# A two-layer hybrid encoder step on eight cores: the gMLP mixing in halves, the last head pair in a new order, three open output tiles in the down projections, and bf16 copies moved to ScalarE

## The edit

Seven edits:

- The mixing goes tile by tile; in each tile first the 128-position products of both groups (the two halves of the partitions), then both 64-position products. `mix_mm` counts both halves.
- The 16 sums of the token norm stand one by one behind each product group of steps 0 to 3 (`one_sum`); each waits for all eight squares. ScalarE's root and VectorE's reciprocal of that norm stand later in their programs.
- ScalarE calls Gelu on one column after the square root of the v norm, ahead of the u tiles.
- In the last pair TensorE makes the scores of the second head group ahead of the turns, and the second piece of wo ahead of the weighing; VectorE's `attended_low` goes between the two maxima, a weight split goes behind them; ScalarE's third exponential goes ahead of a copy.
- `DOWN_FIRST` is 3: three output tiles are opened before the first third part. It holds for both down projections, and with it the order of the weight units.
- The parts of output tile 0 wait for the low parts of the activations tile by tile, and for the bf16 copies ahead of the bf16 products.
- In `LateNorm` and `TokenNorm` ScalarE makes the bf16 copy, behind the square.

```diff
-DOWN_FIRST = 2
+DOWN_FIRST = 3
@@ attention_pe
                 wo_pe(pe, 0, range(PAIRS - 1))
+                scores_pe(pe, 2 * p + 1)
             turn_pe(pe, 4 * p)
...
             turn_pe(pe, 4 * p + 1)
-            scores_pe(pe, 2 * p + 1)
             if more:
+                scores_pe(pe, 2 * p + 1)
                 proj_pe(pe, p + 1, 2)
-            weigh_pe(pe, 2 * p)
-            if not more:
+            else:
                 pe.wait_ge(max_done, ITEMS - 1)
                 wo_pe(pe, 1, range(PAIRS - 1))
+            weigh_pe(pe, 2 * p)
@@ attention_act
             else:
-                splits.up_to(U_WO + 3)
+                exponentials(act, 4 * p + 2)
             copy_turned(act, 4 * p + 1)
             if more:
                 splits.up_to(U_KQ + 2 * p + 5)
+                exponentials(act, 4 * p + 2)
             else:
                 splits.up_to(U_WO + 3)
-            exponentials(act, 4 * p + 2)
             exponentials(act, 4 * p + 3)
@@ attention_dve
             maxima(dve, 4 * p)
+            if not more:
+                attended_low(dve, p - 1)
             maxima(dve, 4 * p + 1)
-            if p:
+            if p and more:
                 attended_low(dve, p - 1)
...
-            else:
-                splits.up_to(U_WO + 3)
             maxima(dve, 4 * p + 2)
             maxima(dve, 4 * p + 3)
+            if not more:
+                splits.up_to(U_WO + 3)
@@ split_product
         for i, t in enumerate(tiles):
+            if parts_from is not None:
+                pe.wait_ge(act_lo, parts_from + t + 1)
             pe.matmul(out[:, :2 * n], w[i][0], hl(t), start=first and i == 0, stop=False, skip_group_check=True)
+        if parts_from is not None:
+            pe.wait_ge(act_bf, parts_from + tiles[-1] + 1)
@@ Norm.act_beside, Norm.act_after, TokenNorm.act_beside
+                self.late.brief_act(act, d)
@@ LateNorm
+        def brief_act(self, act, d):
+            g = self.gain * KT + d
+            act.activation(self.b[:, d, :], self.x[:, d, :], ACT.Copy, scale=gains[:, g:g + 1]).then_inc(n_b, 1)
+
         def dve_beside(self, dve, d):
-            self.brief(dve, d)
             if d:
                 self.low(dve, d - 1)
@@ TokenNorm
+        def one_sum(self, pe, q):
             pe.wait_ge(n_sq, self.at + KT)
-            for i, (c0, rows) in enumerate(TOKENS):
-                for d in range(KT):
-                    mm = pe.matmul(psum[:rows, NORM_BANK, 2 * i:2 * i + 2], normed[:, d, c0:c0 + rows], ones[:, :2],
-                                   start=d == 0, stop=d == KT - 1)
-            mm.then_inc(n_sum, KT)
+            i, d = divmod(q, KT)
+            c0, rows = TOKENS[i]
+            mm = pe.matmul(psum[:rows, NORM_BANK, 2 * i:2 * i + 2], normed[:, d, c0:c0 + rows], ones[:, :2],
+                           start=d == 0, stop=d == KT - 1)
+            if q == 2 * KT - 1:
+                mm.then_inc(n_sum, KT)
@@ Ffn.pe
-                if d == 0:
-                    pe.wait_ge(act_lo, self.at + hi)
-                    pe.wait_ge(act_bf, self.at + hi)
                 split_product(...
-                              part == 0, part == len(DOWN_PARTS) - 1).then_inc(unit_used, 1)
+                              part == 0, part == len(DOWN_PARTS) - 1, self.at if d == 0 else None)\
+                    .then_inc(unit_used, 1)
@@ gmlp_pe
-            mm.then_inc(unit_used, 1)
-            if k == 0:
-                norm_v.sums(pe)
+                    if i == 1 and half == 1:
+                        mm.then_inc(unit_used, 1)
+                    if k < 4:
+                        norm_v.one_sum(pe, 4 * k + 2 * i + half)
...
-            for grp in range(2 * lo, 2 * hi):
-                d, h = divmod(grp, 2)
-                out = psum[HD * h:HD * (h + 1), 5 + i, N1 * (d - lo):N1 * (d - lo + 1)]
-                cols = slice(grp * CK, (grp + 1) * CK)
-                pe.matmul(out, v[:, 0, cols], mix[:, 0, grp, :], start=True, stop=False)
-                mm = pe.matmul(out, v[:CK, 1, cols], mix[:CK, 1, grp, :], start=False, stop=True)
-            mm.then_inc(mix_mm, 1)
+            for d in range(lo, hi):
+                for part, rows in ((0, P), (1, CK)):
+                    for h in range(2):
+                        grp = 2 * d + h
+                        mm = pe.matmul(psum[HD * h:HD * (h + 1), 5 + i, N1 * (d - lo):N1 * (d - lo + 1)],
+                                       v[:rows, part, grp * CK:(grp + 1) * CK], mix[:rows, part, grp, :],
+                                       start=part == 0, stop=part == 1)
+                        if d == hi - 1 and part == 1:
+                            mm.then_inc(mix_mm, 1)
@@ gmlp_act (norm_v.root moved behind the two copies of x_tok; gmlp_dve: norm_v.invert behind norm_u's low parts)
+        act.activation(warm[:, :], ones[:, :1], ACT.Gelu)
```

More of the change, by code:

```diff
@@ L852, in attention_dve, with split_product @@
         attended_low(dve, PAIRS - 1)
-    def split_product(pe, out, n, w, tiles, hl, b, first, last):
+    def split_product(pe, out, n, w, tiles, hl, b, first, last, parts_from=None):
         for i, t in enumerate(tiles):
+            if parts_from is not None:
+                pe.wait_ge(act_lo, parts_from + t + 1)
             pe.matmul(out[:, :2 * n], w[i][0], hl(t), start=first and i == 0, stop=False, skip_group_check=True)
+        if parts_from is not None:
+            pe.wait_ge(act_bf, parts_from + tiles[-1] + 1)
         for i, t in enumerate(tiles):
@@ L951, in act_beside @@
             self.squares(act, d)
+            if self.late:
+                self.late.brief_act(act, d)
         def act_after(self, act):
@@ L957, in act_after @@
                 self.late.high(act, KT - 1)
+                self.late.brief_act(act, KT - 1)
             self.root(act)
@@ L1010, in squares @@
             act.activation(normed[:, d, :], self.x[:, d, :], ACT.Square).then_inc(n_sq, 1)
-        def sums(self, pe, tiles=range(KT)):
+        def one_sum(self, pe, q):
             pe.wait_ge(n_sq, self.at + KT)
-            for i, (c0, rows) in enumerate(TOKENS):
-                for d in range(KT):
-                    mm = pe.matmul(psum[:rows, NORM_BANK, 2 * i:2 * i + 2], normed[:, d, c0:c0 + rows], ones[:, :2],
-                                   start=d == 0, stop=d == KT - 1)
-            mm.then_inc(n_sum, KT)
+            i, d = divmod(q, KT)
[4 more added lines that the diff above has]
+                mm.then_inc(n_sum, KT)
         def root(self, act):
@@ L1041, in act_beside @@
             self.squares(act, d)
+            self.brief_act(act, d)
         def act_after(self, act):
@@ L1329, in gmlp_act @@
         splits.up_to(ahead(U_GV + 1))
-        norm_v.root(act)
         for i, (c0, rows) in enumerate(TOKENS):
@@ L1335, in gmlp_act @@
                 .then_inc(xt_copied, 1)
+        norm_v.root(act)
         splits.up_to(ahead(U_GV + 4))
@@ L1373, in gmlp_dve @@
     def gmlp_dve(dve, splits, norm_v, norm_u, norm_out):
-        splits.up_to(ahead(U_GV + 1))
-        norm_v.invert(dve)
         splits.up_to(ahead(U_GV + 4))
@@ L1383, in gmlp_dve @@
             norm_u.low(dve, d)
+        norm_v.invert(dve)
         splits.up_to(ahead(U_GV + 5))
@@ L1407, in gmlp_dve @@
             splits.up_to(U_GO + min(2 * i + 1, GO_EARLY))
-            dve.wait_ge(mix_mm, i + 1)
+            dve.wait_ge(mix_mm, 2 * (i + 1))
             dve.tensor_tensor(mix_bias[:, lo:hi, :], psum[:, 5 + i, :N1 * (hi - lo)].rearrange("p (d n) -> p d n", n=N1),
```

## The computation

```python
for i in range(DEPTH):                               # DEPTH = 2
    hp = rms_norm(xp, ln_mix[i])
    if i % 2 == 0:                                   # 16 heads of 64 over a band of 9 chunks of 64 keys
        op = band_attn_prompt(hp, w_qkv, rel_bias, w_o)
    else:                                            # gMLP on blocks of 128 positions
        u, v = split(gelu(hp @ w_in)); v = rms_norm(v, v_gain)
        ws = where(chunk_causal_mask(128), w_s, 0)   # one 128 x 128 matrix for each of 16 groups
        mixed = einsum('gpq,bnqgd->bnpgd', ws, vb) + b_s
        op = (u * mixed) @ w_out
    xp = xp + op
    hp = rms_norm(xp, ln_ffn[i])
    a = hp @ w_up                                    # 1024 -> 5632
    c = conv_b + sum(full[:, j:j + T] * conv_w[j] for j in range(3))
    xp = xp + (silu(c_gate) * c_val) @ w_down        # 2816 -> 1024
y = rms_norm(xp, ln_final)
```

## Baseline

| | |
|---|---|
| median of 3 runs | 643.69 us (643.62 to 644.45) |
| profiled execution | 643.94 us |
| its spans, core by core | 636.9, 641.0, 637.5, 637.0, 642.0, 636.9, 641.3, 636.8 us |
| granted TensorE clock, mean of core 4 | 0.960 |
| busy on core 4: TensorE, its weight loads, VectorE, ScalarE | 596.4, 495.4, 480.0, 392.5 us |

### Its profile

One profiled execution on the slowest core, in us unless ns is written; L12 is line 12 of the kernel. 1 busy time (PEld: TensorE's weight loads), 2 busy tenths in 40 slices (PEclk: granted clock), 3 DMA queues, 4 the chain that ended last, 5 costly groups with the idle time before them and its releaser, 6 DMA issues.

```text
span 642.0 us, 12001 instructions; the slowest of 8 cores (636.8 to 642.0 us)
## 1 busy us (share of the span) xinstructions
PE 596.4 (93%) x4448; PEld 495.4 (77%) x4448; DVE 480.0 (75%) x1028; ACT 392.5 (61%) x814; POOL 40.1 (6%) x85
## 2 busy tenths in 40 slices
PE   5999989999999887799999969999998899999795
PEld 3565678788887766699999959965585789999695
DVE  5751257787888757898999999752665988998982
ACT  5631425665565546597878776642554678888661
POOL 0310011221122100000000000000000000000000
PEclk9999999999999968999999989989998799999798
DMA  8562423343244485538768779993094919998901
GB/s 234 164 194 85 129 81 100 88 112 97 84 118 119 103 254 183 155 95 235 254 204 243 207 237 291 307 295 137 1 274 194 321 41 299 310 318 282 312 34 35
DMA packets 35129, 116.03 MB, mean 181 GB/s; under 512 B 4672, under 2 KB 5856, under 8 KB 34944
## 3 DMA queue, kind: packets, MB, share of 16 engines
q1 hardware_dynamic: 31168, 102.46, 50.8%
q0 software_dynamic: 3712, 12.66, 7.2%
q10 hardware_dynamic: 192, 0.15, 0.1%
HBM read 113.34 MB, written 1.92 MB: 180 GB/s over the span
## 4 chain that ended last, share of the span: by engine, by line
PE 70%; DVE 16%; ACT 7%; issue 5%; DMA 1%; DVEq 0%; ACTq 0%
PE psum L858 10%; PE psum L1087 8%; PE psum L1076 7%; PE psum L437 6%; PE psum L860 4%; PE psum L1090 4%; DVE b_lo L283 4%; PE psum L486 3%; PE psum L629 3%; PE psum L487 3%; PE psum L485 3%; PE psum L608 3%; PE psum L439 3%; ACT b_hi L278 2%; DVE a_lo L283 2%
## 5 line engine op out<-in xcount | busy, mean ns | idle before, releaser
L283 DVE TENSOR_TENSOR a_lo<-a_raw,a_hi 128x1024 bf16<-128x1024 f32 (+2 forms) x66 | 70.3, 1081 | 43.2 <-ACT a_hi L278 43.2
L283 DVE TENSOR_TENSOR b_lo<-b_raw,b_hi 128x1024 bf16<-128x1024 f32 (+1 forms) x70 | 81.0, 1184 | 18.6 <-ACT b_hi L278 18.6
L278 ACT ACTIVATE a_hi<-a_raw 128x1024 fp32r<-128x1024 f32 (+2 forms) x66 | 61.3, 946 | 41.1 <-PE psum L487 30.9
L278 ACT ACTIVATE b_hi<-b_raw 128x1024 fp32r<-128x1024 f32 (+1 forms) x70 | 70.0, 1030 | 5.8 <-PE psum L860 5.7
L437 PE MATMUL psum<-gx,a_hi 128*128 128x384 f32 (+1 forms) x384 | 65.2, 321 | 0.0
L437 PEld LDWEIGHTS psum<-gx,a_hi 128*128 128x128 f32 x384 | 58.9, 189 | 3.8 <-issue 3.3
L1152 ACT ACTIVATE conv_t<-psum,taps 128x194 f32<-128x194 f32 (+1 forms) x88 | 38.2, 484 | 30.9 <-DVE psum L1200 30.9
L1087 PE MATMUL psum<-h_hl,b_hi 128*128 128x392 f32 (+1 forms) x296 | 56.3, 332 | 0.0
L1210 DVE SCALAR_TENSOR_TENSOR conv_t<-psum,taps,conv_t 128x194 f32<-128x194 f32 (+1 forms) x176 | 55.7, 378 | 0.0
L858 PE MATMUL psum<-act_hl,b_hi 128*128 128x388 f32 (+1 forms) x216 | 43.8, 347 | 10.5 <-DVE act_hl L1228 10.4
L485 PE MATMUL psum<-a_hi,gx 128*128 128x512 f32 x90 | 52.1, 579 | 0.0
(11 more groups left out here) (206 smaller groups left out, 1256.7 us busy)
## 6 DMA issues: line engine op xcount, KB each, us to landing
b_raw<-in_w_up SPq DMA_DIRECT2D x49, 512.0 KB, 6.9
a_raw<-in_w_up SPq DMA_DIRECT2D x24, 512.0 KB, 7.8
a_raw<-in_w_kq SPq DMA_DIRECT2D x16, 512.0 KB, 3.9
extra_raw<-in_w_up SPq DMA_DIRECT2D x15, 512.0 KB, 6.9
b_raw<-in_w_down SPq DMA_DIRECT2D x14, 512.0 KB, 6.4
b_raw<-in_w_g SPq DMA_DIRECT2D x13, 512.0 KB, 6.7
a_raw<-in_w_down SPq DMA_DIRECT2D x12, 512.0 KB, 7.1
a_raw<-in_w_v SPq DMA_DIRECT2D x16, 256.0 KB, 5.5
```

Source lines behind the costliest of these rows:

```text
L278: act.activation(w_hi[s][:, :width], w_raw[r][:, :width], ACT.Copy).then_inc(hi_made, 1)
L283: engine.tensor_tensor(w_lo[s][:, :width], w_raw[r][:, :width], w_hi[s][:, :width], ALU.subtract)\
```

## Expected

The slowest core, core 4, sets the time, with different engines late in different stages. Its terms 5.6 + 3.1 + 0.7 + 0.6 + 0.2 - 2.4 + 1.2 = 9.0 us gave 634.9 us, range 629.5 to 639.5.

## Measured

Change in run time: -1.4%.

The changed kernel takes 634.4 us (median of 4 runs, 633.9 to 636.43) against 643.7 us (4 runs, 643.62 to 644.45): 9.3 us less, ratio 0.9861 with a 95% interval of 0.9849 to 0.9872. The forecast was 634.9 us. In the profiled executions the time falls from 643.94 to 633.9 us and the span of the slowest core from 642.0 to 632.0.

A forecast was written before the change was run, and what follows sets the result against it.

The forecast's parts named there:

- The forecast's case: Whole kernel: the summed gains and losses on core 4 give 634.9 us, alone from 632.5 to 636.5; chance 0.50.
- (a): Mixing pairs run at the weighing's price and at least one down projection keeps its clock: about 631 us; chance 0.22.
- (b): In the mixing the halves don't overlap, so it stays at 12 us: 640.5 us; chance 0.08.
- (d): Spread two-column sums cost drains between wide products; slower from 0.87 us a sum, 647.4 us at 1.0; chance 0.04.
- Mixing: gMLP mixing: 16 pairs of products at 0.40 us each take 6.4 us instead of 12.0, saving 5.6 us.
- The floor that VectorE's splits set: In the mixing VectorE's remaining split and additions let gating begin at about 482.5 at the earliest; gain at most 7.3 us.
- Last pair: Last head pair: the wait before the first output product becomes about 2.0 us; 3.1 us saved, from 0.9 to 3.6.
- the step on the clock: Last pair: after the shorter wait the full clock holds, so seven products cost 1.50 instead of 2.62 us, 1.12 us saved.
- (c): The clock still falls at the last pair, so 2.2 of its 3.1 us go: 637.1 us; chance 0.12.
- Copies: Both output projections: bf16 copies moved from VectorE to ScalarE save 0.7 and 0.6 us, from 0.3 to 1.5 each.
- Three open tiles: Down projections: two more splits delay the first addition, fourth tiles start slow; 0.2 us gained in the first, 2.4 lost in the second.
- Spread sums: Token norm sums in the gMLP's first stage: plus 1.2 us on core 4, minus 1.8 on core 0.

The follow-up runs named there:

- first experiment: The kernel before with only the mixing's products in the new order: 656.5 us against 661.7 us at the lower clock, ratio 0.9926.

## Afterwards

### Why the prediction was right, and where it wasn't

The time came out 0.5 us below the forecast, and the profiled gain of core 4 is 10.0 us where the sum said 9.0; core 0 gained 5.8 where it said 6.0. The forecast's case is the one that happened, and rivals (a), (b) and (d) fell: a pair costs 0.385 us and not the weighing's 0.28, the halves overlap, and a sum costs 0.2 us, not 0.87. But the terms of core 4 were off by between -1.7 and +1.1 us and partly cancelled; that the time came so near is in part luck.

- **Mixing: right, and for the reason given.** Forecast 5.6 us, measured 5.85, all of it from the order (first experiment). A pair costs 0.385 us where 0.40 was taken; what it costs above the weighing's price is the change of rows, shown by turning the loops. The floor that VectorE's splits set, about 5.2 us by the prediction (482.5 less 477.31), is not reached in the change; with the products at 4.67 us it is, and the gating comes at 5.10.
- **Last pair: the size came out by luck, the step on the clock failed.** "After a wait of 2.04 us in this trace the clock stayed at 1.00, ... so I take the full clock" held on three of eight cores. The wait was 1.91 us as forecast, and core 4's first product started at 224.26 us where 224.4 was forecast; but the clock fell during the products behind it on three cores and some 6 us later on two. The step was read on one core: the trace of before has the same wait of 2.04 us on core 0, where it ends at 265.43, and there half clock follows, as on cores 3, 5 and 7. Windows of before, core 0, then core 4:

```profile
267.00:270.00 3.00, 3.00 (x15) 2.94 (x14) 2.42 (x5) 1.03 (x4) 0.00 (x0) 0.52 0.00 0
```

```profile
267.00:270.00 3.00, 2.17 (x15) 1.76 (x16) 1.32 (x5) 1.14 (x4) 0.00 (x0) 1.00 0.02 5
```

This is the mechanism of rival (c). It didn't cost what (c) said, because core 4 had lost more before than the working counted (a fall was priced at 1.12 us, on the first seven products alone): its window of 230 to 236 us had a clock of 0.50, the seven other cores 0.84 to 1.00, and its stage was 2.3 us above the median. On core 4 the edit is worth 3.9 us even with the fall, at the median 1.6; taken out of the changed kernel it is worth 2.1 us of the stage at the median and 3.2 of the time.
- **Copies: mis-sized.** The terms 0.7 and 0.6 measured 1.2 and 0.8 at the median (0.7 and 0.9 on core 4); the run without them shows 1.4 and 0.9, and 2.6 us of the time. ScalarE does become the late one, as forecast, by 0.86 us; more of VectorE's gain passes through than I kept.
- **Three open tiles: mechanism right, one edit credited to another.** The first addition moved by 1.8 us in both stages (forecast 2.0), the waits ahead of the fourth tiles are 1.91 and 4.59 us on core 4, 3.47 and 3.19 on core 6 (forecast 3.7 and 4.6), and half clock follows on seven of eight cores in down0 and on all in down1. Taking two splits away moves the first addition back by 2.3 us, which shows the cause. But "Net 0.2 us" for down0 measured 1.0 to 1.3, and the run with two tiles leaves this to the waits tile by tile. Down1 lost 2.1 us, forecast 2.4. Each of the shorter waits comes where the clock had already fallen ahead of it, at the third parts, which then ran longer: on core 4 it is 0.50 from 379 to 382 us in down0, on core 6 from 593.5 to 596.5 in down1.
- **Spread sums: each price right, the sum wrong.** The first sum waits 1.09 us and a sum costs 0.22: the stage's 53.96 us less the 52.29 of before at full clock, plus the block's 2.97, less the wait, over 16 (forecast 1.15 and 0.22). Core 4's stage gained 1.4 us, the five cores like core 0 lost 1.7 (forecast 1.2 and 1.8). The step that failed is the closing one, that core 4's account decides: put back into the changed kernel the block takes the same time. With the rest of the change in place the fall behind the block is 1.5 us, not 3.0, and which core is last is settled elsewhere. It is the edit of the down projections that makes the fall smaller: with it alone the stage takes 53.9 us on the four cores with a fall, and in the runs of the mixing alone and of the last pair alone it still takes 55.3 (cores 6 and 1).
- **A term that the sum didn't have.** Up1, which isn't edited, takes 1.7 us more on core 4. Windows of before and of after, core 4, at the end of go and the start of up1:

```profile
502.00:509.00 7.00, 6.18 (x32) 5.94 (x33) 6.76 (x17) 5.01 (x11) 0.00 (x0) 0.51 0.99 342
512.00:516.00 4.00, 3.77 (x38) 3.44 (x37) 3.86 (x11) 2.77 (x6) 0.00 (x0) 1.00 0.73 281
```

```profile
505.00:508.00 3.00, 3.00 (x23) 2.88 (x20) 2.60 (x7) 1.39 (x7) 0.00 (x0) 0.54 0.00 0
```

Before, the slow stretch lay in go, where VectorE is late and a slow TensorE costs nothing; after, a slow stretch lies in up1's first tiles, where every product counts (the cut between go and up1 lies at 518.2 us before and at 504.4 after). The other cores bear this out: before, go takes 16.7 us on all eight, and up1 83.8 on the three with the slow stretch in go (1, 4, 6, those that fall behind the block) and 85.2 on the five that have it at the start of up1. A fall of the clock was moved, not removed, and of the 3.0 us that core 4 lost behind the block up1 gave 1.4 back.

The rule of the Trainium skill that the prediction weighed (TensorE: Matmul & The Clock Gate, Why this matters for your kernels: idle gaps send the clock to half) agrees with the fourth tile of down0: behind waits of 1.9 to 3.5 us the clock is half on seven of eight cores, behind the 1.20 us of the run with two splits less on none, and a first addition 2.3 us earlier gave 3.9 us. In the last pair, behind 1.91 us, it agrees on five cores of eight.

### What to carry to other kernels

When a step is moved in a list of output tiles, look at everything that is ordered by that place: here a look-ahead of eight weight units, counted from the last part, put two more splits ahead of the first addition and turned a gain into a loss; with four held back the two down projections take 9.7 us less than in the changed kernel, about as much as the whole change gave. Price small products of unlike row counts by their changes as well as by their columns, and put the halves of the array side by side with the same rows. The shorter wait came on every core here, the full clock behind it did not: count the clock in the range, ask on which cores it falls and where it falls instead, and test each edit by taking it out of the finished kernel, since the core that is last may be another one there. And when the clock is read as a premise, read it on every core of the trace.

### What the runs showed that I had not expected

- The same wait of 1.9 us on the same program was followed by a fall of the clock at once, by one 6 us later, or by none, on cores of one chip in one execution. A stage without a fall was the same on every core: the gMLP's stage of after agrees to 0.06 us on all eight.
- A change between 128 and 64 rows costs 0.15 us, less than the 0.25 us that the prediction read as its price from the earlier trace rows; where the rest of those 0.25 us goes was not measured by itself.
- ScalarE's bf16 copy takes 0.42 us where VectorE's takes 0.31, and moving it there still shortened the two stages by 1.2 and 0.8 us, since it moved from the late engine to one that had room.
